# Third modulation chunk behind the last value tile, third down weight behind the gathers, two attention heads scored before the gated output tiles

### What does this kernel compute?

```python
for l in range(DEPTH):                                    # DEPTH = 2
    mod = c_act @ w_ada[l] + b_ada[l]                     # 1024 x 6144, in f32
    sh1, sc1, g1, sh2, sc2, g2 = split(mod, 6)
    h = rms_norm(x, attn_norm[l]) * (1 + sc1) + sh1       # x: 512 x 1024
    x = x + g1 * mixer(h, ...)
    h = rms_norm(x, ffn_norm[l]) * (1 + sc2) + sh2
    x = x + g2 * grouped_moe(h, ...)                      # 32 experts, top 2

def mixer(h, ...):
    qg, kg, vg, gg, lf, lb, qn, kn, vn = split(h @ w_in)
    o_gla = rms_norm(scan(qg, kg, vg, decay(lf)) + reversed_scan(...)) * silu(gg)   # 4 heads
    o_na  = neighborhood_attention(rms_norm(qn), rms_norm(kn), vn, rpb)             # 8 heads of 64
    return concat(o_gla, o_na) @ w_out

def grouped_moe(h, ...):                                  # expert e on its own tokens
    y = (silu(xb @ w1[e]) * (xb @ w3[e])) @ w2[e]
```

### What was edited?

It has three parts. First, the `ada` tile 2 follows the fourth value tile of the first half (`v 0 3`) in place of the third; its pieces 10 and 11 are issued ahead of the fourth w_in piece (it was behind it), and VectorE sums pieces 12 and 13 behind the four `z` tiles in place of ahead of them. Second, the sync engine issues w2 of the third turn only when the third turn's gather has landed. Third, heads 0 and 1 are scored, exponentiated and divided between the steps of the `o` tiles; heads 2 and 3 are scored behind the transposes of heads 0 and 1, and not ahead of them.

```diff
 def tile_plan():
-    t += [(("v", 0, c), "a") for c in range(3)] + [(("ada", 2), "d"), (("v", 0, 3), "a")]
+    t += [(("v", 0, c), "a") for c in range(3)] + [(("v", 0, 3), "a"), (("ada", 2), "d")]
...
-        t += [(("ada", 5), "d")] if pre == "qn" else []
-    for d in range(5):
-        if d < 4:
-            t += [(("S", 2 * d + r, i), "d") for i in range(2) for r in range(2)]
-        if d >= 1:
-            t += [(("PT", 2 * d - 2 + r, i), "a") for r in range(2) for i in range(2)]
+        t += [(("ada", 5), "d")] + [(("S", r, i), "d") for i in range(2) for r in range(2)] if pre == "qn" else []
+    for d in range(4):
+        if d in (1, 2):
+            t += [(("S", 2 * d + 2 + r, i), "d") for i in range(2) for r in range(2)]
+        t += [(("PT", 2 * d + r, i), "a") for r in range(2) for i in range(2)]
+        if d == 0:
+            t += [(("S", 2 + r, i), "d") for i in range(2) for r in range(2)]
 # sync engine
                 win_piece(2)
-                ada(8), ada(9)
+                for m in range(8, 12):
+                    ada(m)
                 win_piece(3)
-                for m in range(10, 14):
+                for m in range(12, 14):
                     ada(m)
...
                 pass_on(sp)
+                rounds0 = 0 if l == 0 else more + 1
+                sp.wait_ge(gathered[2].s, rounds0 * 16 + 16)
+                pass_on(sp)
                 load_w2(2, l * NE + 2)
 # TensorE
-                ada_tile(2)
                 for c in range(3, 4):
                     token_tile(("v", 0, c), w, lambda k: hT[:, k, c * P:(c + 1) * P])
+                ada_tile(2)
...
                 ada_tile(5)
+                scores(0)
                 ... the o and oms tiles
-                for n in range(6):
-                    ... scores(n) if n < 4; products of pair n - 2 if n >= 2; transposes of pair n - 1
+                turned(0)
+                scores(1)
+                for n in (2, 3):
+                    scores(n), heads_out(n - 2), turned(n - 1)
+                heads_out(2), turned(3), heads_out(3)
 # ScalarE
-                    squares((pre, 0), n0), squares((pre, 1), n0 + 1)
+                    if pre == "o":
+                        squares((pre, 0), n0), exps(0), squares((pre, 1), n0 + 1), exps(1)
+                    else:
+                        squares((pre, 0), n0), squares((pre, 1), n0 + 1)
...
+                take_turned(0), take_turned(1)
+                exps(2), exps(3)
+                for h in range(4, 10):
+                    ... exps(h) if h < 8, take_turned(h - 2), take_out of the pair
 # VectorE
-                ada_sum(12, 13)
                 for c in range(TT):
                     ... the z tiles
+                ada_sum(12, 13)
                 ada_sum(14, 15)
...
-                ... gated(0) to gated(3), then for h in range(9): score_head(h), divide(h - 1)
+                score_head(0), score_head(1)
+                divide(0)
+                gated(0)
+                divide(1)
+                gated(1), gated(2)
+                gated(3).then_inc(cat_g.s, 1)
+                for h in range(2, 9):
+                    ... score_head(h) if h < 8, divide(h - 1) if h >= 3
```

More of the change, by code:

```diff
@@ L518, in _ @@
                 pass_on(sp)
+                rounds0 = 0 if l == 0 else more + 1
+                sp.wait_ge(gathered[2].s, rounds0 * 16 + 16)
+                pass_on(sp)
                 load_w2(2, l * NE + 2)
                 sp.wait_ge(routed.s, routed.at(l, 1))
-                rounds0 = 0 if l == 0 else more + 1
                 more = reg_counts(sp)
@@ L772, in _, with scores @@
                 ada_tile(5)
+                def scores(n):
+                    pe.wait_ge(dve_took.s, dve_took.at(l, taken[("qn", n)][1]))
+                    for i in range(2):
+                        outs = [free_bank(pe, l, ("S", 2 * n + r, i)) for r in range(2)]
+                        for cb in (2 * i, 2 * i + 1):
+                            q0 = T - P * (cb + 1)
+                            for r in range(2):
+                                rows = slice(64 * r, 64 * r + 64)
+                                last = mm(outs[r][:, (cb % 2) * 256:(cb % 2 + 1) * 256], qn[rows, n, q0:q0 + P],
+                                          kn[rows, n, KEY_AT[cb] * 64:KEY_AT[cb] * 64 + 256], True, True)
+                                if cb % 2:
+                                    last.then_inc(tile_ready.s, 1)
@@ new lines, in turned @@
+                def turned(n):
+                    for g in (2 * n, 2 * n + 1):
+                        pe.wait_ge(prob_done.s, prob_done.at(l, g + 1))
+                        for i in range(2):
+                            out = free_bank(pe, l, ("PT", g, i))
+                            for cb in (2 * i, 2 * i + 1):
+                                for half in range(2):
+                                    last = nc.tensor.transpose(
+                                        out[:, (cb % 2) * 256 + half * P:(cb % 2) * 256 + (half + 1) * P],
+                                        P_sb[:, g % 4, cb, half * P:(half + 1) * P], ident[:, :])
+                            last.then_inc(tile_ready.s, 1)
@@ new lines, in heads_out @@
+                def heads_out(d):
+                    pe.wait_ge(act_took.s, act_took.at(l, taken[("PT", 2 * d + 1, 1)][1]))
+                    if d >= 2:
+                        pe.wait_ge(cat_n.s, cat_n.at(l, d - 1))
+                    for cb in range(4):
+                        q0 = T - P * (cb + 1)
+                        for half in range(2):
+                            for r in range(2):
+                                g = 2 * d + r
+                                last = mm(bank[6 + d % 2][64 * r:64 * r + 64, q0:q0 + P],
+                                          vn[:, KEY_AT[cb] + 2 * half, g * 64:(g + 1) * 64],
+                                          PT_sb[:, r, cb, half * P:(half + 1) * P], half == 0, half == 1)
+                    last.then_inc(on_done.s, 1)
@@ L1184, in _, with exps, take_turned, take_out @@
                     act.dma_start(gtab[:, h, :], src).then_inc(gtab_in.s, 16)
+                def exps(h):
+                    act.wait_ge(smax_done.s, smax_done.at(l, h + 1))
+                    for cb in range(4):
+                        last = F(P_sb[:, h % 4, cb, :], P_sb[:, h % 4, cb, :], ACT.Exp,
+                                 bias=nmx[:, h % 2, cb:cb + 1], accum_out=sm[:, h % 2, cb:cb + 1])
+                    last.then_inc(sexp_done.s, 1)
+                def take_turned(g):
+                    for i in range(2):
+                        b = tile(("PT", g, i))
+                        F(PT_sb[:, g % 2, 2 * i:2 * i + 2, :].rearrange("p c n -> p (c n)"), b[:, :], ACT.Copy
+                          ).then_inc(act_took.s, 1)
+                def take_out(d):
+                    act.wait_ge(on_done.s, on_done.at(l, d + 1))
+                    src = ap_of(bank[6 + d % 2][:, :], T - 1, [[-1, ROWS], [-ROWS, COLS]])
+                    F(cat[:, 4 + d, :].rearrange("p (r c) -> p r c", c=COLS), src, ACT.Copy).then_inc(cat_n.s, 1)
                 for pre, n0 in (("qn", 4), ("o", 8)):
                     ms = pre[0] + "ms"
-                    squares((pre, 0), n0), squares((pre, 1), n0 + 1)
+                    if pre == "o":
+                        squares((pre, 0), n0), exps(0), squares((pre, 1), n0 + 1), exps(1)
+                    else:
+                        squares((pre, 0), n0), squares((pre, 1), n0 + 1)
                     for i in range(4):
@@ L1192, in _ @@
                             squares((pre, i + 2), n0 + i + 2)
-                for h in range(11):
+                take_turned(0), take_turned(1)
+                exps(2), exps(3)
+                for h in range(4, 10):
                     if h < 8:
[L1195 to L1211, removed]
+                        exps(h)
+                    take_turned(h - 2)
+                    if h % 2 == 0:
+                        take_out((h - 4) // 2)
+                take_out(3)
                 squares_of(2, 0), root_of(2, 0), take_x(0)
@@ L1561, in _, with score_head, divide, gated @@
                                        op1=ALU.mult).then_inc(dve_took.s, 1)
-                for i in range(4):
+                def score_head(h):
+                    dve.wait_ge(bm_done.s, bm_done.at(l, h + 1))
+                    for cb in range(4):
+                        if cb % 2 == 0:
+                            b = tile(("S", h, cb // 2))
+                            pass_on(dve)
+                        last = V.tensor_tensor_reduce(
+                            out=P_sb[:, h % 4, cb, :], in0=b[:, (cb % 2) * 256:(cb % 2 + 1) * 256],
+                            in1=bm[h % 6][:, MASK_OF[cb], :], scale=1.0, scalar=3.0 * NEG,
+                            op0=ALU.add, op1=ALU.max, accum_out=mx[:, h % 2, cb:cb + 1])
+                        if cb % 2:
+                            last.then_inc(dve_took.s, 1)
```

(22 more changed lines are left out.)

### What does the profiler show before the change?

One profiled execution on the slowest core, in us unless ns is written; L12 is line 12 of the kernel. 1 busy time (PEld: TensorE's weight loads), 2 busy tenths in 40 slices (PEclk: granted clock), 3 DMA queues, 4 the chain that ended last, 5 costly groups with the idle time before them and its releaser, 6 DMA issues.

```text
span 1858.8 us, 28408 instructions
## 1 busy us (share of the span) xinstructions
PE 1599.1 (86%) x10012; PEld 975.2 (52%) x10012; DVE 928.8 (50%) x1867; ACT 316.3 (17%) x666; POOL 280.5 (15%) x396
## 2 busy tenths in 40 slices
PE   4999997969999778998758999889599889999873
PEld 2465545865555445554435654478455455555441
DVE  5857856254434333343377585744543434434333
ACT  2143326110000000000032333441000000000000
POOL 0004221001112111212100150400011111111110
PEclk8999998978999999989979999999799999999997
DMA  9942441557999999999398216332799999999995
GB/s 346 296 136 69 136 138 46 238 220 297 397 407 406 397 412 415 405 409 399 161 308 271 83 46 215 103 157 109 288 414 402 403 398 416 407 411 411 402 398 220
DMA packets 143999, 538.55 MB, mean 290 GB/s; under 512 B 17070, under 2 KB 101406, under 8 KB 109630
## 3 DMA queue, kind: packets, MB, share of 16 engines
q1 hardware_dynamic: 126352, 514.14, 71.6%
q0 software_dynamic: 11520, 16.82, 2.8%
q10 hardware_dynamic: 6064, 6.78, 1.1%
HBM read 533.48 MB, written 25.20 MB: 301 GB/s over the span
## 4 chain that ended last, share of the span: by engine, by line
PE 46%; DMA 34%; DVE 11%; issue 4%; ACT 2%; SPq 1%; POOLq 0%; POOL 0%; DVEq 0%; ACTq 0%
PE bank L582 42%; DMA ring<-w 16%; DMA pool_a<-xn_rows,tok_now 7%; DMA y_rows<-pool_a,row_now 6%; DVE low L1331 3%; DMA low<-w 2%; PE bank L889 2%; DMA hT<-w_ada 1%; DVE pool_a L1822 1%; DMA pool_b<-b_ada 1%; DVE pool_a L1834 1%; ACT pool_a L1197 1%; ACT pool_a L1204 1%; DVE pool_b L1814 1%; DMA pool_a<-y_rows 1%
## 5 line engine op out<-in xcount | busy, mean ns | idle before, releaser
L582 PE MATMUL bank<-ring,pool_b 128*64 128x256 f32 x3072 | 349.2, 384 | 32.9 <-DMA ring<-w 27.3
L1814 DVE TENSOR_TENSOR pool_b<-bank,A 128x512 f32<-128x512 f32 x72 | 49.8, 692 | 550.3 <-PE bank L889 550.3
L582 PEld LDWEIGHTS bank<-ring,pool_b 128*64 128x64 f32 x3072 | 225.5, 139 | 168.7 <-issue 39.5
L582 PE MATMUL bank<-hT,ring 128*128 128x512 f32 (+1 forms) x672 | 291.4, 602 | 4.2 <-ACT hT L1012 3.6
L582 PE MATMUL bank<-ring,pool_a 128*64 128x512 f32 (+1 forms) x864 | 202.9, 634 | 7.9 <-DMA ring<-w 7.5
L582 PEld LDWEIGHTS bank<-hT,ring 128*128 128x128 f32 (+1 forms) x672 | 123.3, 189 | 155.2 <-issue 149.3
L1228 ACT ACTIVATE pool_a<-bank 128x256 f32<-128x256 f32 x72 | 27.6, 383 | 975.4 <-PE bank L582 964.4
L582 PE MATMUL bank<-ring,hT 128*128 128x256 f32 x768 | 173.5, 385 | 1.5 <-issue 1.5
L582 PEld LDWEIGHTS bank<-ring,hT 128*128 128x128 f32 x768 | 146.5, 193 | 25.8 <-issue 6.2
L1822 DVE RECIPROCAL pool_a<-pool_a 128x256 f32<-128x256 f32 x72 | 126.2, 1753 | 2.5
L582 PEld LDWEIGHTS bank<-ring,pool_a 128*64 128x64 f32 (+1 forms) x864 | 61.3, 147 | 111.4 <-issue 106.5
(11 more groups left out here) (291 smaller groups left out, 1609.8 us busy)
## 6 DMA issues: line engine op xcount, KB each, us to landing
ring<-w SPq DMA_DIRECT2D x129, 2048.0 KB, 27.6
pool_b<-w SPq DMA_DIRECT2D x22, 2048.0 KB
hT<-w SPq DMA_DIRECT2D x22, 2048.0 KB
low<-w SPq DMA_DIRECT2D x22, 2048.0 KB, 30.5
ring<-w_ada SPq DMA_DIRECT2D x38, 1024.0 KB, 16.4
ring<-w_in SPq DMA_DIRECT2D x24, 1024.0 KB, 5.8
pool_b<-w_ada SPq DMA_DIRECT2D x16, 1024.0 KB
ring<-w_out SPq DMA_DIRECT2D x8, 1024.0 KB, 9.1
```

What stands on the lines that cost most here:

```text
L582: return nc.tensor.matmul(out, lhsT, rhs, start=start, stop=stop, skip_group_check=True)
L1814: own(V.tensor_tensor(hgT, b, rep(A2[:, :], SLOTS), ALU.mult), count)
```

### How fast was the old version?

| what | value |
|---|---|
| median of three executions | 1860.5 us |
| the profiled execution, own time | 1860.97 us |
| its span on the core | 1858.8 us |
| TensorE busy | 1599.1 us, 86% |
| VectorE busy | 928.8 us, 50% |
| ScalarE busy | 316.3 us, 17% |
| GpSimd busy | 280.5 us, 15% |
| DMA, mean over the span | 290 GB/s |
| the chain that ended last | TensorE 46%, DMA 34%, VectorE 11%, issue 4% |
| mixer of layer 0, 70 to 395 us | TensorE busy 301.4 of 325 us, DMA share 0.19 to 0.61 |
| expert stage of layer 0, 455 to 582 us | TensorE busy 121.4 of 127 us, DMA share 1.01, 404 GB/s |
| expert stage of layer 0, 582 to 930 us | TensorE busy 296.8 of 348 us, DMA share 0.93, 373 GB/s |

### Did it help?

The edit saved 1.3% of the run time.

The changed kernel takes 1837.08 us (median of four executions, 1834.04 to 1839.66); the kernel before takes 1860.58 us beside it (four, 1859.37 to 1861.59). The ratio is 0.9873, with a 95% interval from 0.9856 to 0.989: 23.5 us faster. The profiled execution took 1834.04 us, with a span of 1831.9 us; that is the fastest of its four, so its trace shows a somewhat larger difference (26.9 us of span) than the medians.

A forecast was written before the change was run, and what follows sets the result against it. TensorE's tile order was taken to bound the mixer, the first gather the expert stage's start. 1860.5 less 11 (third chunk), 8 (early heads) and 6 (down weight) gave 1835.5 us; predicted 1836 us, 8 in 10 between 1826 and 1848 us.

The forecast's parts named there:

- Third chunk: Mixer: TensorE's 5.63 us stand for VectorE's sum and the slow restart vanish; 5.5 us a layer, 11 us in all.
- One step of the reasoning: Mixer: VectorE's pieces 12 and 13 come behind the z tiles, so it gains only 4 to 5 us and TensorE waits some back.
- Two heads scored early: Mixer attention: scores fit into gaps of the o tiles, delaying these about 2.5 us; gain 4 us a layer, 8 us in all.
- Down weight issued behind the gathers: Expert stage start: without the 2 MB load the first gather lands 3 to 5 us sooner, partly hidden; 3 us a layer, 6 in all.
- The way to the other side: Expert stage: DMA engines idle while w2 waits, each layer pays 8 us back, other gains are eaten; about 1866 us; slower 0.03.
- A gain in the mixer passes through the expert stage: Expert stage: weight loads start from events that move with TensorE, so a mixer gain passes through; no separate size.

### Why was the prediction right?

The prediction was 1836 us by 1860.5 - 11 - 8 - 6; measured were 1837.08 us. **The main cause of the gain is that two stands of TensorE went in each layer, the one for the third modulation chunk and the one for the first gather, and that nothing behind them gave the lead back.** With the chunk's part alone undone the kernel took 1847.65 us (9.7 us more than the changed one by the ratios to the kernel before); with the down weight's part alone undone it took 1845.85 us (8.7 us more). With the early heads alone undone it took 1839.84 us (1.5 us more, within the uncertainty). That the sum is within 2 us of the result is partly luck: by the stages the early heads gave 3 us less than counted, and the down weight's part 2.5 us more, of which 1.2 us is owed to when TensorE's clock fell.

*Third chunk: a stand of TensorE for VectorE's sum goes, 11 us expected.* Right in size. TensorE's stand of 5.63 us and the slow sixteen matmuls behind it (5.69 us, where 48 like them took 10.63 us) are gone, and from the first value tile to the output projection the two layers are 6.1 and 5.0 us shorter with this part than without it. Of these, 5.1 and 4.0 us lie where the chunk's work is; the other 1 us in each layer lies in the attention stretch behind, with less time at the lower clock. Two of its three moves were tried by themselves. With the chunk's two last pieces queued behind the w_in piece again TensorE stood 1.96 us for the chunk's tile, and the same stage was 3.0 and 2.4 us longer. With VectorE's sums of pieces 12 and 13 ahead of the z tiles again the stage was 4.5 and 3.6 us longer.

*One step of the reasoning was only half right.* The prediction took the moved sums of pieces 12 and 13 as what would cost some of the gain back. They did cost a stand of 0.99 us, but left where they were they would have cost more: TensorE then stood 2.83 us for VectorE's last z tile and ran the next sixteen matmuls in 3.68 us in place of 1.95 us. Before the change those sums ran (97.27 to 103.81 us) while TensorE, behind its stand, still had the fourth value tile to do (95.95 to 101.64 us) and the gates' tile after it, so they cost it nothing; the change puts that tile ahead of the stand's place, and with it goes what the sums hid behind.

*Two heads scored early, so that their transposes need not wait, 8 us expected.* Mis-sized, and for another reason than the one given: the stages show 1.6 us in layer 0 and 3.4 us in layer 1 when the early heads are undone alone, about 5 us in all, and the times 1.5 us. In layer 0 TensorE's stands for the divided scores fell (4.6 us with the heads undone, 1.4 us with them early), but those for the gated tiles grew (1.6 us, against 3.1 us). From the last query tile but one to the end of the last gated tile VectorE takes 265.65 to 286.12 us, 20.5 us, where it took 273.65 to 289.19 us, 15.5 us: the gated tiles are 5 us late, not 2.5 us as estimated. Six heads are then left and not eight, which gives 31.3 us to the output projection (286.12 to 317.42 us) against 40.7 us in layer 0 before (289.19 to 329.88 us). But some 3 us of the 40.7 us are not owed to the order of the heads: the whole attention stretch, from the g2 tiles, took 203.3 us in layer 0 of the kernel before and 200.4 us in layer 1, which has the same order, with 17.1 and 10.2 us at 1.2 GHz. The prediction read one execution's slow stretch as the rule. TensorE's idle time in that stretch was 16.7 and 17.0 us before, 17.7 and 16.7 us with the heads undone alone, and 16.4 us in both layers of the changed kernel. So the stands shrank by 1.6 us in the two layers together; the other 3.3 us that the early heads show, nearly all in layer 1, are busy time, matmuls at the higher clock (3.4 us at 1.2 GHz in each layer, against 6.8 and 13.7 us with the heads undone alone), which the prediction did not count on. At equal time at 1.2 GHz (6.8 us) a layer without early heads was under 1 us longer than those with them; that the early heads themselves keep the clock up is not shown.

*Down weight issued behind the gathers, so that the first gather lands sooner, 6 us expected.* Right in kind and somewhat under-sized: with this part undone alone TensorE stood 3.2 us in layer 0 and 4.0 us in layer 1 for the first gather, 7.2 us in all. (The stages were 4.5 and 4.0 us longer; see below for the difference.) The gathers land 2.0 to 3.2 us after issue without the load and 4.6 to 6.9 us with it, and the first one is off the chain. The estimate took off too much for the routing work beside it: the gather now lands before that work ends, so the whole of TensorE's stand of 2.77 us (layer 0 before) and 4.53 us (layer 1 before) is gone; in layer 0 another 1.3 us went with sixteen matmuls of the last logit tile, 3.30 us before and 1.96 us after. That is not the load's doing. They took 3.09 us with this part undone, but also 3.23 us and 3.27 us in two kernels that hold the load back, one with the chunk's pieces and one with VectorE's sums in their old places. The granted clock over them was 0.55 to 0.59 where they were slow and 1.00 where they were fast: in one case it fell 0.5 us after the first of them began, in the changed kernel 1.0 us after the last had ended. So 1.3 us of the measured gain in layer 0 is the luck of when the clock fell; why it fell at one time and not the other is open. The Trainium skill, DMA: Bandwidth & Descriptors, section "Issuing engines are not separate DMA queues", says that transfers of the sync engine and of GpSimd run on the same sixteen DMA engines and interleave; by that rule a gather has to share with the load, and the landing times agree.

*The way to the other side*, that the idle DMA engines would cost 8 us a layer, was tested by overdoing it. (The 1866 us given for it does not follow from its terms: 1860.5 us, 6 us off for the gathers, 16 us on and nothing else left make 1870.5 us.) With the load held back until TensorE had used the first turn's w1 (issued at 411.56 us in place of 403.90 us), the kernel took 1847.79 us, 7.6 us more than the changed one by the ratios. The first product started as early, but the expert stages took 4.8 and 5.5 us longer, as long as 2 MB take at about 400 GB/s. So the mechanism is real: the loads pace this stage. In the change it costs nothing, for the load still goes into a gap. Before, no load could start between the third turn's w2 (issued at 410.45 us) and TensorE's release of the first weight (next load at 428.84 us), and the DMA share from 418 to 426 us was 0.05; in the changed kernel the load is issued at 403.90 us and the next at 412.22 us.

*A gain in the mixer passes through the expert stage.* Right: undoing a part moved the expert stage by at most 1.4 us, against 4.8 us and more for a load that joins the busy stretch. Loads start from TensorE's releases, so an earlier first turn starts them all earlier.

The clock: in the routing work ahead of the expert stage TensorE was granted 0.50 of its full speed, 1.2 GHz, from 398.00 to 403.90 us, where it was busy 1.92 of 5.9 us. Behind the 5.63 us stand the granted clock was 0.50 until about 100 us and the sixteen matmuls took 5.69 us, against 10.63 / 3 = 3.54 us for sixteen ahead of it, so removing that stand gave more than its own length. It was so behind the 2.83 us stand (0.54), but not behind the one of 1.96 us. The Trainium skill, TensorE: Matmul & The Clock Gate, Part 1, names the same two levels, 1.2 and 2.4 GHz; the trace agrees.

### What carries over to other kernels?

When a stand is removed, look at what else on the other engines was hidden behind it or behind the work that now comes earlier: here VectorE's sums had to move too, or seven tenths or more of what the chunk's part gave (4.5 of 6.1 us and 3.6 of 5.0 us) would have been lost. A small transfer on the path should not be issued just behind a large one, and here the large one was free while it still fitted in a gap of the DMA engines; once it joined the stretch in which the loads pace the work, its full length was paid. Before a gain is priced from a slow stretch of the trace, look at the same stretch, and at the granted clock over it, in another layer or repetition: a part of the change may be credited with what the clock did.

### What was not expected of the hardware?

Three gathers of 64 rows land in 2.0 to 3.2 us with little beside them and in 4.6 to 6.9 us beside a single 2 MB load. Sixteen matmuls of 128x32 took 1.96 us or 3.1 to 3.3 us at the same place in different kernels, as the granted clock fell behind them or while they ran, with the same order of work ahead of them. The attention part of the mixer took 200.4 to 203.3 us over four layers in its old order, with 6.8 to 17.1 us of it at 1.2 GHz, and 198.5 to 199.8 us over twelve in the new one, with 3.4 or 6.8 us, while TensorE's idle time in it differed by little (16.7 to 17.7 us, against 16.4 us in the changed kernel).
